# Choosing the decode rows' keys by page masks and running counts, with four rows attended at once

## The diff under test

The load of st_C moves into the attention stage, behind that stage's third mask, to another place in the arena; the index keys' places move with it, and the eighth gather of them moves into the last stage. So do small constants of the decode rows (Self, Sel, Q2) move to the end of the attention stage. In the last stage, a running count along each page row (a scan) and one matmul with a triangular matrix give every page's first rank and its last; from these, masks Pm say which of 128 pages holds chosen key j (256 keys, 4 rows), and eight matmuls with Pm bring the page's running counts, its first rank and its physical number to key j's partition; eight compare-and-sum operations give the place in the page, and one operation all eight columns of indices. All 16 gathers follow one another; the four rows' logits, softmax and weighted sums are then done together, at partitions 32*s. ScalarE's copy of the output tile and GpSimd's multiply become one operation on VectorE, and there are four tile buffers instead of three.

Cut to its core (new names; sizes and pools left out):

```diff
+CS = ar[:, 16384:24576].bitcast(F32).rearrange("p (m d) -> p m d", d=128)
...
+ikp = [KIT[:]] + [ar[:, o:o + 4096] for o in (0, 4096, 8192, 12288, 44032, 39424, 34816)]
...
+        w.wait_ge(mk_w, 3)
+        cs_in.then_inc(e.dma_start(out=CS, in_=st_C.rearrange("s h (a p) d -> p (s h a) d", p=128)), 16)
...
-                w.wait_ge(mk_w, 3)
+                w.wait_ge(qk_mm, 144)
                 index_keys(6)
-                index_keys(7)
...
+        w.wait_ge(mk_w, 4)
+        for s_ in range(4):
+            self_w.then_inc(e.tensor_copy(Self[:, s_, :], identf[0:4, s_:s_ + 1].to_broadcast([4, 128])))
+            sel_w.then_inc(e.tensor_copy(Sel[:, s_, :], ident[0:4, s_:s_ + 1].to_broadcast([4, 128])))
+        q2_w.then_inc(e.memset(Q2[:], 0.0))
+        qp_w.then_inc(e.memset(Qpad[:], 0.0))
...
+        for kvh in range(2):
+            qp_w.then_inc(e.tensor_copy(Qpad[:, kvh, :, 0:4], QT[:, kvh * 4:kvh * 4 + 4, 1024:TOK].rearrange("p h s -> p s h")))
...
-    cs_in.then_inc(e.dma_start(out=CS, in_=st_C.rearrange("s h (a p) d -> p (s h a) d", p=128)), 16)
-    sa_in.then_inc(e.dma_start(out=iot, in_=c_iota.partition_broadcast(128)), 16)
-    sa_in.then_inc(e.dma_start(out=sut, in_=c_sut), 16)
+    sa_in.then_inc(e.dma_start(out=rcol[:], in_=c_rcol), 16)
...
+    w.wait_ge(kT_mm, 32)
+    load(1)
+    load(2)
...
+            load(3)
+    sa_in.then_inc(e.dma_start(out=iot, in_=c_iota.partition_broadcast(128)), 16)
     w.wait_ge(cn_w2, 12)
...
     for s_ in range(4):
...
+    new_z.then_inc(e.memset(kg[:, :, 2, :], 0.0))
+    new_z.then_inc(e.memset(vg[:, :, 2, :], 0.0))
+    w.wait_ge(new_z, 2)
+    nw_kv.then_inc(e.dma_start(out=kg[0:1, :, 2, :], in_=ks_out.rearrange("(o s) d -> o s d", o=1)), 16)
+    nw_kv.then_inc(e.dma_start(out=vg[0:1, :, 2, :], in_=vs_out.rearrange("(o s) d -> o s d", o=1)), 16)
+    w.wait_ge(id_w, 1)
+    for s_ in range(4):
         for hf in range(2):
...
+            at = bass.IndirectOffsetOnAxis(ap=i128[:, 2 * s_ + hf:2 * s_ + hf + 1], axis=0)
+            g_in[s_].then_inc(e.indirect_dma_start(out=kg[:, s_, hf, :], out_offset=None, in_=ck, in_offset=at), 16)
+            g_in[s_].then_inc(e.indirect_dma_start(out=vg[:, s_, hf, :], out_offset=None, in_=cv, in_offset=at), 16)
...
+    for s_ in range(4):
+        ins = e.matmul(PB[3][32 * s_:32 * s_ + 32, 0:1], lhsT=Mk[:, s_, 128:129].to_broadcast([128, 32]), rhs=onesf[:, 0:1], start=True, stop=True)
+    nm_mm.then_inc(ins)
+    group(18)
+    w.wait_ge(incl_w, 4)
+    w.wait_ge(su_in, 16)
+    po_mm.then_inc(e.matmul(PB[2][:, 0:4], lhsT=sutb[:], rhs=RX[:, :, 127], start=True, stop=True))
+    group(19)
+    w.wait_ge(pm_w, 8)
+    for j in range(8):
+        ins = e.matmul(PB[j // 3][:, j % 3 * 136:j % 3 * 136 + 131], lhsT=Pm[:, j // 2, j % 2 * 128:j % 2 * 128 + 128],
+                       rhs=RX[:, j // 2, 0:131], start=True, stop=True)
+    ch_mm.then_inc(ins)
+    for n in (20, 21, 22):
+        group(n)
+
+    def turn(s_):
+        w.wait_ge(g_in[s_], 64)
+        w.wait_ge(nw_kv, 32)
+        w.wait_ge(kgT_w, s_ - 1)
...
+                ins = e.transpose(PBH[2 + s_ % 2][:, (kvh * 3 + tl) * 128:(kvh * 3 + tl + 1) * 128], kg[:, s_, tl, kvh * 128:(kvh + 1) * 128], ident[:])
...
+    turn(0)
+    group(23)
+    turn(1)
+    group(24)
+    turn(2)
+    group(25)
+    turn(3)
+    group(26)
+    w.wait_ge(kgT_w, 4)
+    for kvh in range(2):
+        for s_ in range(4):
+            ins = e.matmul(PB[kvh][32 * s_:32 * s_ + 32, 0:384], lhsT=Qpad[:, kvh, s_, :], rhs=KgT[:, s_, kvh, :], start=True, stop=True)
+        lg_mm.then_inc(ins)
+    group(27)
+    for kvh in range(2):
+        w.wait_ge(pbf_w, kvh + 1)
+        for tl in range(3):
+            ins = e.transpose(PBH[2 + kvh][:, tl * 128:(tl + 1) * 128], pbf[:, kvh, tl * 128:(tl + 1) * 128], ident[:])
+        pp_mm.then_inc(ins)
+        group(28 + kvh)
+    for kvh in range(2):
+        w.wait_ge(pts_w, kvh + 1)
+        for s_ in range(4):
...
+                ins = e.matmul(PB[kvh][:, 400 + 4 * s_:404 + 4 * s_], lhsT=vg[:, s_, tl, kvh * 128:(kvh + 1) * 128],
+                               rhs=PTs[:, kvh, tl, 32 * s_:32 * s_ + 4], start=(tl == 0), stop=(tl == 2))
+        o_mm.then_inc(ins)
+    group(30)
+    group(31)
...
+    w.wait_ge(att_w, 2)
+    w.wait_ge(yp_w, 29)
...
+            qb_w.then_inc(e.copy(QB[:, n // 2, :], PB[6]))
...
-    w.wait_ge(cs_w, 4)
+    w.wait_ge(sc_mm, 16)
...
+    square(4)
+    keys_out(0)
+    keys_out(1)
+    keys_out(2)
+    square(5)
+    keys_out(3)
+    for kvh in range(2):
+        w.wait_ge(s4_w, kvh + 1)
+        ex_w.then_inc(e.activation(lg[:, kvh, :], lg[:, kvh, :], AF.Exp, bias=s4[:, 2 + kvh:3 + kvh], accum_out=s4[:, 4 + kvh:5 + kvh]))
+    for kvh in range(2):
+        w.wait_ge(pp_mm, kvh + 1)
+        pts_w.then_inc(e.copy(PTs[:, kvh, :, :].rearrange("p t q -> p (t q)"), PBH[2 + kvh][:, 0:384]))
+    square(6)
+    square(7)
...
+        w.wait_ge(sq_w, 3 * t + 3)
+        w.wait_ge(f_in, 16)
+        yn_w.then_inc(e.scalar_tensor_tensor(out=yt[t % 4][0:p, :], in0=yt[t % 4][0:p, :], scalar=sq3[0:p, t % 4, 2:3], in1=fnw_bc[0:p, :],
+                                             op0=ALU.mult, op1=ALU.mult))
...
+        if k in (10, 14):
+            scale((k - 10) // 4)
+        if k == 12:
+            w.wait_ge(c_out, 32)
+            step(e.memset(BIAS[:, 0:257], 0.0))
+            step(e.memset(BIAS[:, 257:384], NEG))
...
-
+    for s_ in range(4):
+        incl_w.then_inc(e.tensor_tensor_scan(RX[:, s_, 0:128], onesf[:], Mk[:, s_, 0:128], 0.0, op0=ALU.mult, op1=ALU.add))
...
+    w.wait_ge(incl_w, 4)
+    w.wait_ge(po_mm, 1)
+    step(e.tensor_copy(offS[:, 0, :], PB[2][:, 0:4]))
+    step(e.tensor_tensor(offS[:, 1, :], offS[:, 0, :], RX[:, :, 127], op=ALU.add))
+    step(e.tensor_scalar(RX[:, :, 128], offS[:, 0, :], 256.0, None, op0=ALU.min))
+    w.wait_ge(sa_in, 32)
+    for s_ in range(4):
+        pm_w.then_inc(e.tensor_scalar(Pm[:, s_, :], iot, offS[:, 0, s_:s_ + 1], None, op0=ALU.is_ge))
+    for s_ in range(4):
+        w.wait_ge(pm_w, s_ + 1)
+        pm_w.then_inc(e.scalar_tensor_tensor(out=Pm[:, s_, :], in0=iot, scalar=offS[:, 1, s_:s_ + 1], in1=Pm[:, s_, :], op0=ALU.is_lt, op1=ALU.mult))
+    add(18)
+    w.wait_ge(ch_mm, 1)
+
+    for j0, n in ((0, 3), (3, 3), (6, 2)):
+        sd.then_inc(e.tensor_copy(c3[:, j0:j0 + n, :], PB[j0 // 3][:, 0:136 * n].rearrange("p (j q) -> p j q", q=136)[:, :, 128:131]))
+    w.wait_ge(sd, sd.n)
+    sd.then_inc(e.scalar_tensor_tensor(out=pg[:], in0=c3[:, :, 2], scalar=128.0, in1=c3[:, :, 1], op0=ALU.mult, op1=ALU.add))
+    step(e.tensor_tensor(kk[:].rearrange("p (s a) -> p s a", a=2), rcol[:].unsqueeze(1).to_broadcast([128, 4, 2]),
+                         c3[:, :, 0].rearrange("p (s a) -> p s a", a=2), op=ALU.subtract))
+    for j in range(8):
+        cl_ = e.tensor_scalar(Pm[:, j // 2, j % 2 * 128:j % 2 * 128 + 128], PB[j // 3][:, j % 3 * 136:j % 3 * 136 + 128], kk[:, j:j + 1], 0.0, op0=ALU.is_le, op1=ALU.add, accum_out=cj[:, j:j + 1])
+        sd.then_inc(cl_)
+    w.wait_ge(sd, sd.n)
+    id_w.then_inc(e.scalar_tensor_tensor(out=i128[:], in0=pg[:], scalar=128.0, in1=cj[:], op0=ALU.mult, op1=ALU.add))
+    add(19)
+    scale(2)
+    add(20)
+    scale(3)
+    for n in (21, 22, 23):
+        add(n)
+    scale(4)
+    for n in (24, 25):
+        add(n)
+    for kvh in range(2):
+        w.wait_ge(lg_mm, kvh + 1)
+        step(e.scalar_tensor_tensor(out=lg[:, kvh, :], in0=PB[kvh][:, 0:384], scalar=SC_ATT, in1=BIAS, op0=ALU.mult, op1=ALU.add))
+        step(e.tensor_reduce(s4[:, kvh:kvh + 1], lg[:, kvh, :], AX.X, ALU.max))
+        step(e.tensor_scalar(s4[:, 2 + kvh:3 + kvh], s4[:, kvh:kvh + 1], -1.0, None, op0=ALU.mult), s4_w)
+    add(26)
+    for kvh in range(2):
+        w.wait_ge(ex_w, kvh + 1)
+        step(e.reciprocal(s4[:, 6 + kvh:7 + kvh], s4[:, 4 + kvh:5 + kvh]))
+        step(e.tensor_scalar(pbf[:, kvh, :], lg[:, kvh, :], s4[:, 6 + kvh:7 + kvh], None, op0=ALU.mult), pbf_w)
+    add(27)
+    scale(5)
+    add(28)
+    for kvh in range(2):
+        w.wait_ge(o_mm, kvh + 1)
+        att_w.then_inc(e.tensor_tensor(QT[:, kvh * 4:kvh * 4 + 4, 1024:TOK], PB[kvh][:, 400:416].rearrange("p (s h) -> p h s", h=4),
+                                       AZd[:, kvh * 4:kvh * 4 + 4, :], op=ALU.mult))
+    for n in (29, 30):
+        add(n)
+    scale(6)
+    add(31)
+    scale(7)
```

More of the change, by code:

```diff
@@ L84, in build_program @@
     c_sut = din("c_sut", [128, 128])
-    c_iota = din("c_iota", [1, 17 + 16 + 128])
+    c_iota = din("c_iota", [1, 256])
+    c_rcol = din("c_rcol", [128, 2])
     st_n = din("st_n", [4, 512])
@@ L934, in build_program @@
             pt_f = sb("pt_f", [128, 2, 4], F32, fin)
+            Q2 = sb("Q2", [128, 4, 2, 16], BF16, fin)
+            Qpad = sb("Qpad", [128, 2, 4, 32], BF16, fin)
             at = contextlib.ExitStack()
@@ L1264, in build_program @@
                     ftmp = ar3[:, 2048:6144].bitcast(F32).rearrange("p (g k q) -> p g k q", g=2, k=2)
```

(140 more changed lines are left out.)

176 lines of the change are left out of this document (20 added, 156 removed).

## The program it belongs to

```python
def dsa_sample(q, k_new, v_new, qi, ki_new, wi, cache_k, cache_v, cache_ik, page_table):
    ki_past = cache_ik[page_table].reshape(Bd, past, IDX_DIM)
    ki_all = jnp.concatenate([ki_past, ki_new.astype(ki_past.dtype)], axis=1)
    scores = indexer_scores(qi, ki_all, wi)
    _, idx = lax.top_k(scores, topk)                      # topk = 256
    ...
    phys = jax.vmap(lambda pt, ii: pt[ii])(page_table, ip // PAGE_SIZE)
    off = ip % PAGE_SIZE
    kg = jnp.where(in_past[..., None, None], cache_k[phys, off], gather_rows(k_new, inew))
    vg = jnp.where(in_past[..., None, None], cache_v[phys, off], gather_rows(v_new, inew))
    return sparse_attend(q, kg, vg, valid)
# after both branches, for prompt and decode rows:
x = x + jnp.concatenate([a, mo], axis=-1) @ w_out;  y = rmsnorm(x, final_norm_w)
```

## Where the time went without the edit

| what | value |
|---|---|
| median of 3 runs (lowest, highest) | 1883.06 us (1881.18, 1891.03) |
| profiled execution: its time; span of its slowest core | 1882.43 us; 1880.8 us |
| busy over the span: PE, DVE, ACT, POOL | 82%, 56%, 42%, 14% |
| last stage, 1500 to 1550 us: PE busy, granted clock, DMA share | 23.04 us of 50, 0.50, 0.99 |
| 1550 to 1600 us | 23.10 us of 50, 0.52, 0.49 |
| 1600 to 1625 us | 22.72 us of 25, 0.86, 0.19 |
| 1700 to 1725 us | 13.53 us of 25, 0.78, 0.15 |
| 1800 to 1825 us | 8.46 us of 25, 0.66, 0.15 |
| 1850 to 1881 us | 7.02 us of 31, 0.61, 0.09 |

### Profiler output for the unedited kernel

One profiled execution on the slowest core, in us unless ns is written; L12 is line 12 of the kernel. 1 busy time (PEld: TensorE's weight loads), 2 busy tenths in 40 slices (PEclk: granted clock), 3 DMA queues, 4 the chain that ended last, 5 costly groups with the idle time before them and its releaser, 6 DMA issues. The chain is left out here.

```text
span 1880.8 us, 28503 instructions; the slowest of 8 cores (1863.3 to 1880.8 us)
## 1 busy us (share of the span) xinstructions
PE 1535.3 (82%) x10082; PEld 793.1 (42%) x10082; DVE 1047.3 (56%) x1540; ACT 784.9 (42%) x1277; POOL 253.9 (14%) x207
## 2 busy tenths in 40 slices
PE   1399999999999997999999995888999744885552
PEld 1255555555555554544444541223444433433220
DVE  2234444444444323355989978888990045677662
ACT  3224233342433210145666666887777522211112
POOL 1000000000000000000013220003211115124332
PEclk9799999999999998999999997999999855987776
DMA  8941312213111143322445414004310194141111
GB/s 190 191 131 48 95 61 85 87 48 115 63 62 42 57 116 72 64 46 46 75 84 108 103 43 140 1 1 84 66 31 1 30 218 137 57 157 51 30 29 29
DMA packets 73531, 145.49 MB, mean 77 GB/s; under 512 B 31105, under 2 KB 48793, under 8 KB 64422
## 3 DMA queue, kind: packets, MB, share of 16 engines
q0 software_dynamic: 11664, 49.91, 15.8%
q1 hardware_dynamic: 60514, 93.76, 15.3%
q10 hardware_dynamic: 1216, 0.01, 0.0%
HBM read 163.36 MB, written 30.20 MB: 103 GB/s over the span
## 5 line engine op out<-in xcount | busy, mean ns | idle before, releaser
L1010 ACT ACTIVATE ar<-ps 128x1024 bf16<-128x1024 f32 x252 | 256.9, 1023 | 193.4 <-PE ps L988 191.2
L1164 PE MATMUL ps<-big 128*128 128x352 bf16 (+1 forms) x1920 | 315.5, 309 | 0.1
L496 PE MATMUL ps<-W_mv,hT 128*128 128x512 bf16 x1024 | 245.4, 395 | 0.0
L1164 PEld LDWEIGHTS ps<-big 128*128 128x128 bf16 x1920 | 170.1, 97 | 129.7 <-issue 57.7
L1059 DVE TENSOR_SCALAR_CACHE_REDUCE ar<-ar,TH 128x4096 bf16<-128x4096 f32 (+2 forms) x54 | 203.4, 3766 | 4.6
L1336 ACT ACTIVATE ar<-ps 128x512 bf16<-128x512 f32 x288 | 171.4, 597 | 73.6 <-PE ps L1303 70.8
L496 PEld LDWEIGHTS ps<-W_mv,hT 128*128 128x128 bf16 x1024 | 103.7, 102 | 117.8 <-issue 18.2
L988 PE MATMUL ps<-KIT,ar 64*128 64x512 bf16 x576 | 114.0, 392 | 24.0 <-ACT ar L1010 22.9
L1302 PE MATMUL ps<-QT,big 128*128 128x512 bf16 x288 | 110.9, 385 | 18.6 <-PEq L1097 13.9
L791 DVE SCALAR_TENSOR_TENSOR big<-big,ssq 128x2048 bf16<-128x2048 f32 (+1 forms) x33 | 77.4, 2344 | 76.5 <-ACT ssq L675 62.9
L1311 PE MATMUL ps<-ar,big 128*128 128x512 bf16 x288 | 109.6, 381 | 10.6 <-ACT ar L1343 10.5
(11 more groups left out here) (407 smaller groups left out, 2277.1 us busy)
## 6 DMA issues: line engine op xcount, KB each, us to landing
big<-xk SPq DMA_DIRECT2D x32, 1024.0 KB, 6.6
big<-w_own POOLq DMA_DIRECT2D x40, 512.0 KB, 5.4
ar<-xk SPq DMA_DIRECT2D x5, 1024.0 KB, 4.8
y_out<-ar SPq DMA_DIRECT2D x5, 1024.0 KB
W_mv<-w_mv POOLq DMA_DIRECT2D x2, 2048.0 KB, 22.2
scr_h<-hT SPq DMA_DIRECT2D x8, 512.0 KB, 4.4
big<-scr_h SPq DMA_DIRECT2D x4, 1024.0 KB, 8.6
ar<-scr_m SPq DMA_DIRECT2D x16, 256.0 KB, 4.2
```

The costliest lines, as they stand in the source:

```text
L496: ins = e.matmul(out, lhsT=hT[:, c, hslot(s), :], rhs=wt[:, c, :], start=(c == 0), stop=(c == NCH - 1))
L1010: relu_a.then_inc(e.activation(Rb[:, R % 8, :, :], PS[:, b:b + 2, :], AF.Relu))
L1164: ins = e.matmul(bank_of(job)[:, 0:n], lhsT=Wu[:, u % NWU, c, :], rhs=hT2[:, c, t0:t0 + n], start=(c == 0), stop=(c == NCH - 1))
```

## On the chip

The kernel now needs 7.5% less time.

The changed kernel takes 1744.79 us (median of 4 runs, 1742.17 to 1745.21) against 1883.14 us before: a ratio of 0.9255, 95% interval 0.9227 to 0.9283, 138.35 us less. The profiled execution took 1744.37 us, its slowest core, number 2, 1742.8 us.

What follows compares the result with a forecast made beforehand. The last stage was taken as bound by chains of waits, not by an engine. Savings of 32 us ahead of the halvings, 8 in them and 98 behind the mask sum to 138 us, giving 1745 us, between 1722 and 1778.

Steps and rivals of the forecast that it cites:

- 32 us ahead of the halvings of the threshold: Last stage up to the halvings: they start at about 1570 us instead of 1603, 32 us less.
- 8 in them: Halvings with their groups, 81 us before: GpSimd's multiplies go, VectorE's two scalings in part replace them, 8 us off.
- 98 behind the mask: From mask to decode rows' output matmuls: 176 us before, 75 to 80 expected, 98 us less.
- the end as it was: From the first of the decode rows' output matmuls to the end: 21 us, which stays.
- The step from mask to indices: Behind the mask: some 13 us, of which two output groups cover about 7.
- the 16 gathers: Behind the indices: 1.48 and 1.16 us of GpSimd's time each, 21 us, with output groups running under them.
- The 75 to 80 us for the whole: Whole stretch from mask to decode rows' output matmuls: groups, indices, gathers, then logits, softmax and sums, 75 to 80 us.
- 176 us from the first product behind the mask: Old kernel's stretch from after the mask, 1684 us, to the decode rows' output matmuls at 1860: 176 us.
- the load of st_C: Start of the last stage: this load takes 34.87 us, the states' first products wait for it; the change removes it.
- the 15.5 us wait of ScalarE: Before the halvings: ScalarE waits 15.5 us for GpSimd's new states before turning the prompt's state; the change removes it.
- eight rounds of scoring at 8.5 us: Ahead of the halvings: eight rounds of turning and scoring remain, some 8.5 us each.
- The strongest way to the other side: TensorE stays at clock 0.50 through 32 groups (112 us); added loads and serial gathers cost the rest: 1895 us; slower 0.02.

## Looking back

### Why the prediction was right, and where its terms were off

The forecast was 1745 us, between 1722 and 1778, and the kernel takes 1744.79. It was a sum of three savings, 32 us ahead of the halvings of the threshold, 8 in them, 98 behind the mask, with the end as it was. Measured are 17.5, 7.7, 108.9 and 3.7. The mechanisms that it named were there, but the total is so close since the first term was 14.5 us too large and the others 14.3 too small together; that it hit to 1 us is luck.

**The main cause** is the path from the mask to the decode rows' output matmuls: 178.5 us before, 69.6 after, 108.9 of the 138 us. There the old kernel made each row's indices, took them through DRAM, gathered, attended, and only then was free for the next. In its chain of waits one row's scan starts 44 us after the last one's (1751.7 and 1795.8 us), and the indices of the row take 30 of them. Pieces of one row (the rank's second digit on VectorE, 8.91 us where another row's took 0.31, the 128 matmuls, the trip):

```profile
1759.13 8.91 DVE ar L2064
...
1775.79 4.43 PE ps L1744 x128
1781.46 1.32 DMA scr_idx<-i
```

Taking work out in steps shows the shares. The old kernel without the forming of the indices (ranks, one-hot codes, 128 matmuls a row) took 124.9 us for the stretch: 53.6 us less. Without the trip of the indices through DRAM as well, 99.7 us: 25.2 us less. And the changed kernel, with only the joint attention of four rows undone, took 94.7 us where it takes 69.6: 25.1 us. The first two shares were taken out of the old kernel and the third put back into the new one, so they need not add up; 5 us are left over. A fourth cause stands behind that remainder and no run isolates it. The old kernel with no index work at all (99.7 us) is slower than the new one with its 13 us of index work and its rows attended one by one (94.7 us). Above all the old one gathers a row only when the row before has been attended to (GpSimd waited 33.7 us for that), and the new one issues all 16 gathers one behind the other; the groups' places and the tiles' scaling differ too. By these figures the difference is worth 5 us, and up to 13 more for the index work that it makes up for: an estimate of 5 to 18 us.

**Behind the mask, 98 us forecast, 108.9 measured.** The mechanism was right. The step from mask to indices was put at 13 us and took 13 (first scan 1653.5, indices at 1666.5 us), and the 16 gathers, put at 21 us, took 23.3 to issue (1667.3 to 1690.6). The 75 to 80 us for the whole were too many: the output groups lay over nearly all of the other steps (TensorE was busy for 56.7 of the 73 us from 1653 to 1726), and the decode rows' output matmuls came 35 us after the last gather was issued (1690.6 and 1725.7 us). Of the 10.9 us, 2.5 come from the start alone: the forecast counted 176 us from the first product behind the mask, the measured 178.5 start at the scan.

**Ahead of the halvings, 32 us forecast, 17.5 measured.** The forecast had the load of st_C and the 15.5 us wait of ScalarE for GpSimd's new states both going, and eight rounds of scoring at 8.5 us. This term was mis-sized, and in two places. The rounds were put at 68 us and the rest up to the first count of the halvings at 8. The changed kernel takes 75 us from the stage's first matmul to the last score, and then 15.7 us go by until the first count.

Both removals are real: with the st_C load alone put back in the last stage the halvings began 19.1 us later, and with ScalarE's wait put back besides, another 7.0 us. These make 26 us where 17.5 were gained, since the load, put back, took 42.85 us and only 34.87 in the old kernel; why was not tried. Between the two traces the stretch that held the load, up to the square of the decode rows' hidden values, fell by 11.1 us (73.1 to 62.0), and the one behind it by 6.4 (35.1 to 28.7).

**Why the wait of 15.5 us was worth 6 to 7.** From the end of the scores' reductions to the first count it is 20.5 us before and 14.1 after (medians of eight cores). Two things ate the rest of the wait. First, three products on VectorE for the decode rows' hidden values, 4.7 us together, ran under the wait before. They stand ahead of the bounds' small operations in VectorE's order, so now these wait for them: the bounds' first reduction comes 5.1 us behind the scores, not 15.1, which gives 10.0 us and not 15.5. Second, the small operations from there to the first count used to run when GpSimd had finished; now they run beside it, and take 9.1 us instead of 5.4. The timeline of the kernel before, with the last of the three products and the end of the wait (start us, length us, engine, line, operation, out<-in):

```profile
1584.94 2.48 DVE L1971 TENSOR_TENSOR big<-HS,MZd 128x32 bf16<-128x32 f32 x1
...
1593.83 0.43 ACT L1815 COPY ar<-ps 128x128 f32<-128x128 f32 x2 [15.49 <-POOL ar L1586]
...
1598.37 0.15 DVE L2027 TENSOR_TENSOR g<-g 4x1 f32<-4x1 f32 x1
...
1598.87 0.22 DVE L2029 TENSOR_SCALAR R<-identf,g 4x4 f32<-4x4 f32 x1
1599.19 0.22 DVE L2030 TENSOR_SCALAR R<-identf,g 4x4 f32<-4x4 f32 x1
```

and the same three small operations after, among GpSimd's state operations, behind the last of the three products:

```profile
1570.51 2.49 DVE L1961 TENSOR_TENSOR big<-HS,MZd 128x32 bf16<-128x32 f32 x1
...
1573.93 0.96 DVE L2018 TENSOR_TENSOR g<-g 4x1 f32<-4x1 f32 x1
1574.84 1.89 POOL L1603 TENSOR_TENSOR ar<-ar,SCB 128x1024 f32<-128x1024 f32 x1
...
1575.25 1.51 DVE L2020 TENSOR_SCALAR R<-identf,g 4x4 f32<-4x4 f32 x1
1576.86 2.37 DVE L2021 TENSOR_SCALAR R<-identf,g 4x4 f32<-4x4 f32 x1
1576.88 2.34 POOL L1605 TENSOR_TENSOR ar<-ar,big 128x1024 f32<-128x1024 f32 x1
```

Sixteen numbers take 2.37 us instead of 0.22, and the operation ends just as GpSimd's does. It is so on all eight cores. With ScalarE's wait for GpSimd put back, so that these operations run behind GpSimd again, both tensor_scalar operations took 0.22 us on all eight. The reductions nearby, at 1566.6 and 1567.4 us, keep their 0.69 us. The Trainium skill, page "SBUF — State Buffer", section "Who interferes with whom", says that a VectorE instruction with two SBUF inputs contends with a GpSimd instruction that reads SBUF, that tensor_scalar can when it runs in a two-port mode, and that tensor_reduce on trn2 never does. This trace agrees: 0.96 us instead of 0.15 for the first kind, 2.37 instead of 0.22 for the second, 0.69 unchanged for the third.

**In the halvings, 8 forecast, 7.7 measured.** GpSimd's multiplies of 4.5 us went, and VectorE's two scalings of 2.35 us came. TensorE's waits for VectorE's counts fell from 9.8 to 6.3 us (three and four waits, core 0). No run takes this part by itself.

**The end, no change forecast, 3.7 us measured.** The forecast put this term at nothing, though the change takes an operation out of it: the last tile's scaling was 2.01 us on ScalarE and then 4.51 on GpSimd, and is one operation of 2.34 us on VectorE.

**The strongest way to the other side** had TensorE at its lower clock through all 32 groups. It did not come: the granted clock was 1.00, that is 2.4 GHz, from 1600 to 1675 and from 1700 to 1725 us. Only two groups were slow: the first, behind the scoring, with 5.66 us instead of 3.5, and the one behind TensorE's wait of 14.4 us for the gathers, with 6.05; from 1680 to 1690 us the granted clock was 0.50, that is 1.2 GHz.

**Contention taken out.** With the x and y transfers beside the gathers cut to a few columns the first wait for a gather fell from 14.4 to 4.7 us, but the stretch lost only 2.6 us. As the trace reads, the next limit lay just behind: GpSimd's 16 issues, most of them 1.25 us apart. That was read and not tried.

### What to carry to other kernels

A chain that handles rows one after another is worth cutting by its latencies, not its busy time: here three causes of it (index forming 53.6 us, a trip through DRAM with an engine standing in line behind it 25.2 us, half-microsecond attention steps repeated eight times 25.1 us) were of one kind, and doing all rows in one pass removed all three. Before counting a removed wait at its full length, look at what ran under it, at what ran after it, and against whom that will now run. And when a forecast hits, compare term by term: here two errors of 14 us had cancelled.

### What was not expected of the hardware

GpSimd's first two gathers took 3.00 and 2.50 us to issue and the others 0.95. Timeline of the changed kernel, core 2:

```profile
1667.07 2.35 DVE L1974 SCALAR_TENSOR_TENSOR ar<-ar,sq 128x2048 f32<-128x2048 f32 x1
1667.31 3.00 POOL L1634 DMA_INDIRECT ar<-ck,i  x1 [84.43 <-DVE i L2072]
...
1669.93 2.35 DVE L1974 SCALAR_TENSOR_TENSOR ar<-ar,sq 128x2048 f32<-128x2048 f32 x1
1670.62 2.50 POOL L1635 DMA_INDIRECT ar<-cv,i  x1 [0.30 <-issue]
...
1673.42 0.95 POOL L1634 DMA_INDIRECT ar<-ck,i  x1 [0.30 <-issue]
```

Each of the two ends 0.8 to 0.9 us after the scaling that ran beside it, so they seem held by it. The other cores bear this out. All eight show 3.00 and 2.50 to 2.54 us for the first two; on core 5 the last gather fell beside a scaling too and took 2.94; with the x and y transfers cut, a third gather fell beside one on seven cores and took 2.12 to 2.76. In the kernel before, a gather beside VectorE's reduction of 2.29 us took 0.94 to 1.02.

The Trainium skill, page "SBUF — State Buffer", section "Who interferes with whom", has tensor_tensor take only the read side of the ports that VectorE shares with GpSimd, and infers that it doesn't stall the making of a DMA's descriptors. These rows speak against carrying that over to an indirect DMA beside a scalar_tensor_tensor operation, which has two SBUF inputs as well. An indirect DMA also has its indices to read from SBUF, so it may be its reading that waits; no run tells the two apart.
